# Slots above 128 of an expert in blocks of 32 on four column groups of TensorE

**Trace summary.** How to read it: one execution, slowest core, us unless ns; L and a number is a source line. 1 busy time by engine, 2 the same in 40 slices (tenths; PEclk the granted TensorE clock), 3 DMA queues, 4 the chain that set the end, 5 groups by cost and what they waited for, 6 DMA issues and landing times.

```text
span 1763.1 us, 21417 instructions
## 1 busy us (share of the span) xinstructions
PE 1508.2 (86%) x8256; PEld 1209.9 (69%) x8256; DVE 1118.1 (63%) x1354; ACT 703.6 (40%) x632; POOL 263.9 (15%) x322
## 2 busy tenths in 40 slices
PE   6998899889589999997899958997795899999870
PEld 5786679757378777774499947786574788777630
DVE  3435560444678888874479985525265888888627
ACT  3323021330357777671122121224122676777501
POOL 0101010001202112113200101100011122122106
PEclk9999899999889999998989979999896999999985
DMA  8610342183459999996652210205804799999822
GB/s 309 224 50 30 98 140 84 50 335 141 159 204 360 354 346 358 347 352 248 190 167 72 73 52 34 98 25 183 342 23 160 285 356 361 348 346 354 331 96 105
DMA packets 108225, 360.92 MB, mean 205 GB/s; under 512 B 12603, under 2 KB 42331, under 8 KB 91233
## 3 DMA queue, kind: packets, MB, share of 16 engines
q1 hardware_dynamic: 86784, 308.43, 48.3%
q0 software_dynamic: 17808, 47.63, 7.5%
q10 hardware_dynamic: 3553, 3.73, 0.7%
HBM read 343.59 MB, written 33.04 MB: 214 GB/s over the span
## 4 chain that ended last, share of the span: by engine, by line
PE 42%; DVE 25%; DMA 16%; issue 7%; ACT 6%; POOL 2%; ACTq 1%; SPq 0%; DVEq 0%; POOLq 0%
PE ps L583 14%; DMA raw<-in_w_gate_dram 12%; DVE wlo L1792 8%; PE ps L600 7%; PE ps L960 5%; PE ps L1096 3%; DVE xlo L1583 3%; ACT whi L1385 3%; DVE wlo L1580 3%; PE ps L616 2%; DVE arena L2086 2%; PE ps L816 2%; PE ps L838 2%; DVE gb L2086 2%; PE ps L791 1%
## 5 line engine op out<-in xcount | busy, mean ns | idle before, releaser
L1792 DVE TENSOR_TENSOR wlo<-raw,whi 128x2048 fp32r<-128x2048 f32 x192 | 435.6, 2285 | 89.9 <-ACT whi L1385 89.7
L1385 ACT ACTIVATE whi<-raw 128x2048 fp32r<-128x2048 f32 x192 | 367.5, 1916 | 157.0 <-DMA raw<-in_w_down_dram 104.0
L960 PE MATMUL ps<-whi,xhi 128*128 128x512 f32 x768 | 291.4, 406 | 34.1 <-issue 16.8
L960 PE MATMUL ps<-wlo,xhi 128*128 128x512 f32 x768 | 285.6, 399 | 0.0
L960 PE MATMUL ps<-whi,xlo 128*128 128x512 f32 x768 | 284.8, 398 | 0.0
L960 PEld LDWEIGHTS ps<-whi,xhi 128*128 128x128 f32 x768 | 144.2, 191 | 71.5 <-issue 35.5
L1583 DVE TENSOR_TENSOR xlo<-ps,xhi 128x1024 fp32r<-128x1024 f32 (+2 forms) x112 | 109.6, 980 | 98.1 <-ACT xhi L1226 35.5
L960 PEld LDWEIGHTS ps<-wlo,xhi 128*128 128x128 f32 x768 | 146.6, 191 | 34.8
L960 PEld LDWEIGHTS ps<-whi,xlo 128*128 128x128 f32 x768 | 146.8, 191 | 33.0
L583 PE MATMUL ps<-whi,xhi 128*128 128x512 f32 (+1 forms) x464 | 152.6, 411 | 8.8 <-DVE wlo L1580 6.7
L1580 DVE TENSOR_TENSOR wlo<-raw,whi 128x2048 fp32r<-128x2048 f32 x48 | 108.7, 2287 | 63.4 <-ACT whi L1222 63.2
(11 more groups left out here) (337 smaller groups left out, 2166.3 us busy)
## 6 DMA issues: line engine op xcount, KB each, us to landing
raw<-in_w_gate_dram SPq DMA_DIRECT2D x66, 1024.0 KB, 8.5
raw<-in_w_up_dram SPq DMA_DIRECT2D x66, 1024.0 KB, 7.3
raw<-in_w_down_dram SPq DMA_DIRECT2D x66, 1024.0 KB, 7.4
raw<-in_cache_mem_k_dram SPq DMA_DIRECT2D x16, 1024.0 KB, 6.0
raw<-in_cache_mem_v_dram SPq DMA_DIRECT2D x16, 1024.0 KB, 7.9
raw<-in_w_k_dram SPq DMA_DIRECT2D x8, 1024.0 KB, 10.4
raw<-in_w_v_dram SPq DMA_DIRECT2D x8, 1024.0 KB, 10.6
raw<-in_w_q_dram SPq DMA_DIRECT2D x8, 1024.0 KB, 5.2
```

Source lines behind the costliest of these rows:

```text
L960: mm = pe.matmul(ps[:, bank + half, :], x[:, k, :], w[s][:, at:at + 512], start=(k == 0 and n == 0), stop=(k == 2 * k_unit - 1 and n == 2))
L1385: act.activation(whi[s % RING][:, :], raw[r % RING][:, :], ACT.Copy).then_inc(sig("hi_made"), 1)
L1792: dve.tensor_tensor(wlo[s % RING][:, :], raw[r % RING][:, :], whi[s % RING][:, :].bitcast(F32), ALU.subtract).then_inc(sig("lo_made"), 1)
```

**Starting point.**

| what | value |
|---|---|
| median of 3 runs | 1768.77 us (1767.2 to 1770.35) |
| the profiled execution's own time / its span | 1764.86 us / 1763.1 us |
| busy share PE, PEld, DVE, ACT, POOL | 86%, 69%, 63%, 40%, 15% |
| loads of w_gate, w_up and w_down, 1 MB each | 66 of each (16 experts x 2 units x 2 layers are 64) |
| the software queue's packets from 1672 to 1675.8 us (the last expert's store) | 0.52 MB |
| chain that ended last, by engine | PE 42%, DVE 25%, DMA 16%, issue 7%, ACT 6% |

**Task.**

```python
def hier_moe(x, w_group, b_group, w_router, b_router, w_gate, w_up, w_down):
    ...
    expert_id = g_sel[:, None] * EXPERTS_PER_GROUP + top_i
    gates = jnp.sum(jax.nn.one_hot(expert_id, N_EXPERTS, dtype=jnp.float32) * top_w[..., None], axis=1)
    hg = jnp.einsum('md,edf->mef', xf, w_gate)
    hu = jnp.einsum('md,edf->mef', xf, w_up)
    hid = jax.nn.silu(hg) * hu * gates.astype(x.dtype)[..., None]
    y = jnp.einsum('mef,efd->md', hid, w_down)
    return y.reshape(n, t, d)
...
        hp = layer_norm(DN_ALPHA * hp + hier_moe(hp, *moe_w), ln_g[l, 2], ln_b[l, 2])
        hs = layer_norm(DN_ALPHA * hs + hier_moe(hs, *moe_w), ln_g[l, 2], ln_b[l, 2])
```

**Change tried.** The unit of a further block falls from 128 to 32 slots, so up to 26 blocks can be listed instead of 8. A block's 32 rows are the stationary operand of four products that write to the four groups of 32 partitions of a PSUM bank: for gate and up each group takes one of the four contraction pieces of a weight unit, and products with a matrix of stacked identities add the four groups while turning the result; for down each group takes a quarter of the output columns. The result is scattered into `expert_rows` (as quarter rows of 256 columns), and `combine` handles it like any other row, so the product with the one-hot matrix, the separate gates and the initial fill of the table with zeros go. The first block's rows are found and gathered within the last expert's step in each layer, whether there is a block or not. Its down weights are loaded into buffers of the high parts (`whi`). `combine` starts its fetches after the block's store has landed.

```diff
-    LEVELS = -(-TOK // SLOTS) - 1
-    FURTHER = 2 * TOK // SLOTS
+    BLK = 32
+    LEVELS = -(-(TOK - SLOTS) // BLK)
+    FURTHER = 2 * LEVELS
...
         def again_slot(l, unit):
-            return raw[(MOE_RAW[l] + 6 * EXPERTS + unit % 4) % RING]
+            if unit < 4:
+                return raw[(MOE_RAW[l] + 6 * EXPERTS + unit) % RING][:, :]
+            return whi_rows[(MOE_SPL[l] + 6 * EXPERTS + unit - 8) % RING][:, :]
...
                             if k == 2:
-                                sp.wait_ge(again(l, "used"), 2 + q + 6 * i)
+                                if isinstance(i, int):
+                                    sp.wait_ge(sig("split_used"), MOE_SPL[l] + 6 * EXPERTS - 3 + q)
...
                     sp.wait_ge(again(l, "used"), 1 + 6 * n)
+                    sp.wait_ge(again(l, "copied"), 1)
                     sp.wait_ge(sig(f"xg{l}_tr"), past(f"xg{l}_tr") + EXPERTS)
                     sp.dma_start(mem_rows, a["mem_prompt"][0].rearrange("(m p) n -> p m n", p=P)).then_inc(sig("mem_landed"), 16)
...
+            def find_further(l, i):
+                pe.wait_ge(again(l, "hit"), 1 + i)
...
+                for t in range(TILES):
+                    mm = pe.matmul(ps[:, 7, 0:3], hit[0][:, t, :], tok3[0][:, t, :], start=(t == 0), stop=False)
+                mm = pe.matmul(ps[:, 7, 0:3], ones[:, :], nobody[:, :], start=False, stop=True)
+                mm.then_inc(again(l, "tok_mm"), 1)
+
+            def further_columns(l, i):
+                pe.wait_ge(again(l, "gathered"), 16 + 16 * i)
...
+                for k in range(KC):
+                    mm = pe.transpose(pair_chunks(C_)[:, k, 0:rows_], unit_rows(xg[0][0:rows_, :], k), ident[0:rows_, 0:rows_])
+                mm.then_inc(again(l, "tr"), 1)
...
+                    if c == EXPERTS - 1:
+                        find_further(l, 0)
...
             def further(l):
+                further_columns(l, 0)
+                pe.wait_ge(sig(f"hid{l}"), past(f"hid{l}") + EXPERTS)
+                pe.wait_ge(sig(f"hid{l}_lo"), past(f"hid{l}_lo") + EXPERTS)
                 pe.wait_ge(sig(f"ye{l}"), past(f"ye{l}") + EXPERTS)
...
+                    pe.wait_ge(again(l, "copied"), 1 + i)
+                    for part in range(2):
+                        pe.wait_ge(again(l, f"landed{part}"), 32 + 32 * i)
+                        for q in range(2):
+                            for g in range(4):
+                                mm = pe.matmul(ps[head_rows(g), part, :], rowsT[:, 4 * q + g, :],
+                                               again_slot(l, 2 * part + q)[:, 512 * g:512 * g + 512],
+                                               start=(q == 0), stop=(q == 1), skip_group_check=True)
+                            mm.then_inc(again(l, "used"), 1)
+                    pe.wait_ge(again(l, "silu"), 1 + 2 * i)
+                    pe.wait_ge(again(l, "hid"), 1 + 2 * i)
+                    for part, sums in enumerate((silu, hid)):
+                        for k in range(4):
+                            at = (4 * part + k) * BLK
+                            mm = pe.matmul(ps[:, 6, at:at + BLK], sums[:, k * P:(k + 1) * P], stacked, start=True, stop=True)
                     mm.then_inc(again(l, "tr"), 1)
...
-                    for part in range(2):
-                        for q in range(2):
-
-                            pe.wait_ge(again(l, f"landed{q}"), 32 + 48 * i)
-                            for kk in range(4):
-                                mm = pe.matmul(ps[:, part, :], rowsT[:, 4 * q + kk, :], again_slot(l, 2 * part + q)[:, 512 * kk:512 * kk + 512],
-                                               start=(q == 0 and kk == 0), stop=(q == 1 and kk == 3))
...
+                    pe.wait_ge(again(l, "hid"), 2 + 2 * i)
+                    pe.wait_ge(again(l, "landed2"), 32 + 32 * i)
                     for q in range(2):
                         for kk in range(2):
+                            for g in range(4):
+                                at = 1024 * kk + 256 * g
+                                mm = pe.matmul(ps[head_rows(g), 2, 0:256], hidT[:, 2 * q + kk, :], again_slot(l, 4 + q)[:, at:at + 256],
+                                               start=(q == 0 and kk == 0), stop=(q == 1 and kk == 1), skip_group_check=True)
                         mm.then_inc(again(l, "used"), 1)
-
-                    pe.wait_ge(again(l, "copied"), 4 + 4 * i)
-                    for t in range(TILES):
...
-                                mm = pe.matmul(ps[0:m, 2 * (t % 2) + half, :].rearrange("p (k n) -> p k n", k=2),
-                                               hitT[:, t // 2, P * (t % 2):P * (t % 2) + m], y[:, 2 * half:2 * half + 2, :],
-                                               start=y is y_hi, stop=y is y_lo)
-                        mm.then_inc(again(l, "share_mm"), 1)
-                    pe.wait_ge(again(l, "added"), 1 + TILES + TILES * i)
+                    pe.wait_ge(again(l, "y"), 1 + i)
...
                     act.wait_ge(again(l, "used"), 3 + 6 * i)
-                    act.activation(silu, ps[:, 0, :], ACT.Silu).then_inc(again(l, "silu"), 1)
+                    act.activation(silu, ps[:, 0, :], ACT.Copy).then_inc(again(l, "silu"), 1)
+                    act.wait_ge(again(l, "tr"), 2 + 2 * i)
+                    act.activation(siluT, ps[:, 6, 0:4 * BLK].rearrange("p (k n) -> p k n", k=4), ACT.Silu).then_inc(again(l, "silu"), 1)
...
-                link(dve.tensor_scalar(kept, rank[:, :, :], SLOTS - 0.5, None, ALU.is_lt))
...
+                    if c == EXPERTS - 1:
+                        further_hits(l, 0, link)
...
+                    if c == EXPERTS - 1:
+                        further_tokens(l, 0, link)
...
                 for r in range(LEVELS):
-                    dve.tensor_scalar(level[:, r, :], count, SLOTS * (r + 1) + 0.5, None, ALU.is_gt)
+                    dve.tensor_scalar(level[:, r, :], count, SLOTS + BLK * r + 0.5, None, ALU.is_gt)
...
+            def further_tokens(l, i, then):
+                dve.wait_ge(again(l, "tok_mm"), 1 + i)
...
+                dve.tensor_reduce(own_row, ps[:, 7, 1:3], AX, ALU.add)
+                then(dve.tensor_reduce(own_tok, ps[:, 7, 0:2], AX, ALU.add))
+                dve.scalar_tensor_tensor(own_row, own_row, 4.0, column_group, ALU.mult, ALU.add)
+                then(dve.tensor_scalar(own_tok, own_tok, float(TOK - 1), None, ALU.min))
+                dve.tensor_copy(row_next[0], own_row)
+                dve.tensor_copy(tok_of[0], own_tok).then_inc(again(l, "tok"), 1)
...
+            def further_gather(l, i):
+                pool.wait_ge(again(l, "tok"), 1 + i)
...
+                pool.indirect_dma_start(again_gathered(l), None, h_dram, bass.IndirectOffsetOnAxis(tok_of[0][0:BLK, 0:1], 0),
+                                        bounds_check=TOK - 1, oob_is_err=False).then_inc(again(l, "gathered"), 16)
...
                 def one_block(i):
...
+                    pool.wait_ge(again(l, "y"), 1 + i)
+                    further_mark(l, 1 + 2 * i)
+                    pool.indirect_dma_start(y_dram.rearrange("r (g n) -> (r g) n", g=4), bass.IndirectOffsetOnAxis(row_next[0][:, 0:1], 0),
+                                            y_groups, None, bounds_check=8 * TOK - 1, oob_is_err=False).then_inc(again(l, "stored"), 16)
+                    pool.wait_ge(again(l, "stored"), 16 + 16 * i)
...
-                if l == 0:
-                    link(pool.memset(no_rows, 0.0))
-                    empty = y_dram.rearrange("r (q n) -> (r q) n", n=256).rearrange("(p s) n -> p s n", p=P)
-                    pool.dma_start(empty, no_rows.unsqueeze(1).to_broadcast([P, empty.shape[1], 256])).then_inc(sig("stored"), 16)
-                    stores += 1
-                    pool.wait_ge(sig("stored"), 16 * stores)
```

More of the change, by code:

```diff
@@ L225, in trunk_kernel @@
         raw = [sb(f"raw{i}", [P, UW]) for i in range(RING)]
+        whi_at = nc.sbuf_base
         whi = [sb(f"whi{i}", [P, UW], F32R) for i in range(RING)]
+        whi_rows = [nc.alloc_sbuf_tensor_at(f"whi_rows{i}", [P, UW], F32, offset=whi_at + 4 * UW * i) for i in range(RING)]
         wlo = [sb(f"wlo{i}", [P, UW], F32R) for i in range(RING)]
@@ L339, in trunk_kernel @@
         hidT_lo = xlo[:, 0:4, P:2 * P]
[L340 to L347, removed]
-        total = [area(10864 + 24 * i, EXPERTS // 2 + EXPERTS) for i in range(2)]
[L349 to L353, removed]
-        group_exp = area(10936, TILES * GROUPS, "p (t g) -> p t g", t=TILES)
[L355 to L360, removed]
+        is_of = area(5920, FURTHER * EXPERTS, "p (j e) -> p j e", j=FURTHER)
+        nth = area(6400, FURTHER * EXPERTS, "p (j e) -> p j e", j=FURTHER)
+        level = area(10656, LEVELS * EXPERTS, "p (r e) -> p r e", r=LEVELS)
+        total = [area(10864 + 24 * i, EXPERTS // 2 + EXPERTS) for i in range(2)]
+        group_exp = area(10936, TILES * GROUPS, "p (t g) -> p t g", t=TILES)
+        first_rank = area(10960, FURTHER)
```

(148 more changed lines are left out.)

31 lines of the change are left out of this document (2 added, 29 removed).

**Predicted.** The prediction took the overflow block's serial chain at the end of layer 1 as the bound: 26 us gained there less 10 for listing and layer 0, about 16, gives 1753 us, range 1742 to 1764.

**Outcome.** New time over old: 0.9928, so faster.

The changed kernel takes 1756.31 us (median of 7 runs, 1745.34 to 1760.57) against 1768.64 us before (7 runs, 1764.2 to 1770.35). The ratio is 0.9928, 95% interval 0.9905 to 0.9951: 12.7 us faster, between 8.7 and 16.8.

A forecast was written before the change was run, and what follows sets the result against it.

The forecast's parts named there:

- Its terms against the change: Listing 3.5 us in each layer, token finding 1.2 in layer 0, memory rows loading later about 2.5; taken as 10 us.
- The 26 us at the end of layer 1: Overflow block after layer 1's last expert: shorter serial chain, combination starting near 1693 instead of 1718.8, 26 us gained.
- Products, 6 us forecast: Block's products at the sample scores' four-group rate: gate and up about 4 us, down about 2.
- Gathering within the last expert: End of layer 1: gathering moves into the last expert, so the block's products should start near 1673.3 us.
- Storing instead of sharing out: End of layer 1: sharing out goes; store starts near 1685, lands 3 us later, then rows are fetched back, about 5.
- its 14 us for copies, turning, issue, store and fetch: Layer 1's block: 5 us copies and turning, 1 to issue, 3 for the store to land, about 5 to fetch.
- The longer list, 3.5 us a layer forecast: VectorE lists 26 rows instead of 8 while weights wait: some 4 us per layer, counted as 3.5 each.
- Layer 0's extra 3.7 us: Layer 0: token finding inside the last expert costs 1.2 us, memory rows loading later about 2.5.
- The zero fill: Initial zero fill of the table: removing it should bring nothing.
- The rival that the forecast named: Block's products: column groups run one after another, products keep 24 us, time near 1772 us; chance of slower 0.07.

**Why the prediction was right, and where its terms were off.**

The forecast was 1753 us, 16 less than before, in a range of 1742 to 1764; the kernel takes 1756.31 us, 12.3 less. Direction, range and mechanism held. The main cause: the block of overflowing rows at the end of layer 1 stands alone on the path between the last expert and the combination, and the way from VectorE's product of the last expert's hidden rows (`silu` times up) to the combination takes 23.9 us less, 34.15 instead of 58.05. About 9 us of this are given back by a list of blocks that has grown and is made, in both layers, while weights wait for VectorE. The forecast's gain of 26 us was 2 too high and its cost of the list 2 too low; layer 0's cost, put too high, offsets part of that. Its terms against the change add up to 10.7 us, which it took as 10.

**The 26 us at the end of layer 1** were 23.9 (the same way took 34.96 us in the changed kernel with a short list, and 59.25 in the kernel before with the long one, so the figure holds to about one us). By pieces, from VectorE's last hidden product to the combination's first operation, where the second piece starts at GpSimd's mark ahead of the last expert's store:

| piece (us) | before | after |
|---|---|---|
| last expert's down product and its copy | 10.66 | 11.27 |
| to the block's first product (find, gather, turn) | 9.69 | 1.84 |
| gate and up | 16.88 | 5.15 |
| to down (copies, turn) | 2.20 | 3.55 |
| down | 7.15 | 1.93 |
| to the combination (sharing out before; store and fetch after) | 11.47 | 10.41 |

- *Products, 6 us forecast:* 7.1 measured, 17.0 less than before. The forecast took its rate from sample scores that already ran in four groups. With all gate and up products put into one column group, and all else left as it is, they took 13.89 us instead of 5.15 and the kernel 1765.08 us: running side by side is the cause, not the narrow operand. The term was a microsecond short because the granted clock over gate and up was 0.70, while the sample scores that gave the rate ran at 1.00: at 0.50 four instructions start every 0.85 us, at 1.00 every 0.43. The Trainium skill, "TensorEngine Tiling (Array Packing)", Key Properties, says that different tiles can load weights and multiply in parallel; this trace agrees. For widths up to 32 its Theoretical Speedup is up to 4 times; down shows 3.7 (7.15 to 1.93 us, both at a granted clock of 1.00).
- *Gathering within the last expert, first product forecast at 1673.3, 1.9 us after the old mark:* 1.84 after the mark, but the mark itself comes 0.6 later for VectorE's extra work ahead of the last down product. With find and gather put back behind the last expert in both layers the kernel took 1771.02 us, so that nothing was left of the change's gain: 9.3 us longer at the end of layer 1 and 8.7 in layer 0, where an empty gather then holds up the next stage.
- *Storing instead of sharing out* is nearly a draw: the store's landing (2.81 us) and the fetch behind it (4.70 us), with the copy, the mark and the issues around them, take 10.41 us where products and additions to the token rows took 11.47. It was not tried alone. The forecast had seen that the fetch, which used to run early, would come behind the store: its 14 us for copies, turning, issue, store and fetch were 13.96 (3.55 and 10.41).

**The longer list, 3.5 us a layer forecast,** cost 4.45 in each. The tables' share was well sized: with the long list alone in the kernel before, first to second expert grew by 3.4 us in each layer, and the kernel by 7.4 us (ratio 1.0042, interval 1.0026 to 1.0058). The step that fell short is what was left out: four small fills and three additions, for the column group numbers and the stacked identities, stand in the same chain, 1.05 us a layer. The list's cost reaches the end: with the list cut back to 8 blocks the changed kernel took 1750.41 us. An operation grew from 292 to 593 ns as 128 elements became 416. The Trainium skill, "VectorE: DVE Perf Modes", section "The TRN2 errata", gives (N+151)/0.96 ns for float32 tensor_tensor, by its own measurements at 512 and 2048 elements; an estimate by it is 291 and 591 ns, and this trace agrees at these smaller sizes too.

**Layer 0's extra 3.7 us** (finding the block's tokens within the last expert 1.2, loading later the memory rows that layer 1's attention reads 2.5) show as 1.96 on the way from the last hidden product to the memory rows' first product, 18.75 us instead of 16.79; work ahead of that product is not in it. From there to the first expert of layer 1 seven traces, of both kernels and of the five variants, lie between 553.1 and 556.3 us, so that 2 us can't be followed through it. A longer delay can: with find and gather put back behind the last expert, 8.7 us later at the memory rows' first product, this way took 556.0 us, and nothing was made up for. The 1.96 us are likely carried through too; they were not tried alone.

**The combination** itself took 45.12 us instead of 44.31, which the forecast had as equal. The difference is real (44.96 to 45.16 in the five traces with the new block, 44.29 and 44.31 in the two without), its cause open. **The zero fill** was to bring nothing, and up to 265 us that holds: the fill's transfer was issued at 253.4 us, the chain of waits before holds TensorE's, VectorE's and ScalarE's work from 249 to 265 us and no step of GpSimd or of a transfer, and the products that follow begin at 264.99 us in the old trace and 264.74 in the new one. The transfer took 18.5 us to land; what its end did to the work behind 265 us was not looked at alone.

Together: 23.9 less 8.9, 2.0 and 0.8 is 12.2 us, beside 12.3 between the medians. That they agree so closely is in part luck, since the interval on the measured gain is 8.7 to 16.8 us. The pair of profiled executions, 1764.86 and 1759.25 us, differs by only 5.6, mostly since the stretch from the second to the last expert of layer 1 was 4.5 us longer in the new one. This does not follow the change: the same stretch was 265.9 us in the two variants that changed only the block's products, 273.7 in the change itself, 270.6 in the variant with find and gather behind the last expert, 272.5 in that with the short list, and 269.2 and 270.3 in the kernel before and with the long list added to it. Such a stretch should be compared over several runs or by marks close to the change.

**The rival that the forecast named,** column groups that run one after another (1772 us), did not come true for either product: gate and up took 5.15 us and down 1.93, where one after another gate and up alone took 13.89.

**What to carry to other kernels.**

Rows that overflow a fixed tile cost by the serial chain that they start, not by their number: one block, here an estimated six or seven rows, by the bytes that the software queue moved, held the path for 47 us after the last expert's result. Shorten its serial steps by starting what doesn't need the last result early (indices, gather, weights), and give a short stationary operand all column groups at once. Count the preparation as well: a list sized for the worst case is paid for in every layer, used or not, so one would put it where the engine waits anyway, or size it in two steps; neither was tried here.

**What the runs showed of the hardware.**

- Products in separate column groups overlap even when they are not issued round robin: with four instructions in a row for each group, gate and up took 5.36 us, and 5.33 in alternating order in the kernel with the short list, both at a granted clock of 0.68. With eight in a row, down took 4.59 us instead of 1.93, both at a granted clock of 1.00. Down's instructions are half as wide (256 columns instead of 512), so whether their number or their width makes the difference is open.
- The granted clock over the same products differed with when they came. With find and gather behind the last expert, TensorE was idle for 6.35 us before the block's rows were turned; the clock fell to 0.50, the lower of its two levels (1.2 and 2.4 GHz), in that time, was 0.58 over gate and up (6.23 us) and 0.50 over down (3.64 us). In the change the idle time was 1.38 us, and the clock 0.70 (5.15 us) and 1.00 (1.93 us); it was 1.00 over down in all four traces with the early gather. So in these traces the early gather also made the products cheaper. The idle time just before is not all that counts: with all of gate and up in one group the clock over them was 1.00, though the program up to them is the same.
